# Running all 128 first-matrix expert blocks ahead of the second-matrix blocks, with every low part made on VectorE

## The chip, the cores and the metric

The kernel runs on one core of one Trainium2 chip. The metric is the device time of one execution in microseconds (us), the median of several runs. The engines are TensorE (PE in the profile; PEld is its weight load), VectorE (DVE), ScalarE (ACT), GpSimd (POOL) and SyncE (SP), which here only issues loads.

## The reference

The reference is a two-part network on 256 tokens of width 1024: a convolution layer and a latent-attention layer with their feed-forward parts, and then a block with band attention, an mLSTM branch and a "PEER" expert layer. Only the expert layer matters for the change. It has 128 x 128 experts; for each token and head the 16 best are found from two lists of 128 sub-key scores, and a softmax over their scores gives the gates:

```python
s = jnp.einsum("thpd,hpnd->thpn", q, sub_keys).astype(jnp.float32)
s_top, i_top = lax.top_k(s, PEER_TOPK)
cand = (s_top[:, :, 0, :, None] + s_top[:, :, 1, None, :]).reshape(PEER_BLOCK, PEER_HEADS, PEER_TOPK * PEER_TOPK)
best, ci = lax.top_k(cand, PEER_TOPK)
...
gate = jax.nn.softmax(best, axis=-1)
u = u_exp[e]
v = v_exp[e]
act = jax.nn.gelu(jnp.einsum("thkd,td->thk", u, xb))
return jnp.einsum("thk,thkd->td", (gate * act).astype(xb.dtype), v)
```

## The kernel before, in words

The kernel does not gather experts. It computes the activation of every expert for every token, multiplies it with a gate that is zero where the expert was not chosen, and multiplies the result with the whole second matrix. The weights come as one stream of 522 blocks of 128 x 1024 floats. The last 256 of them (from block p0 on) are the expert layer: 128 blocks of the first matrix, called U blocks here, and 128 of the second, called V blocks. Block i of either kind holds the experts whose first key is i.

Each engine runs its own instructions strictly in the order in which they are written, with semaphores between engines. Every block takes the same way. SyncE loads it into one of three slots (`RING = 3`). ScalarE makes the rounded copy `wh` (`hi`, lines 916 to 921), which waits for the load and for TensorE's last use of the slot, three blocks earlier. VectorE, or GpSimd, makes the low part `wl = raw - wh` (`lo`, lines 1280 to 1284, or lines 437 to 443). TensorE multiplies with 24 matmuls (`three`, lines 458 to 460). `ahead(blk)` makes the part of the block two further on (`LEAD = 2`).

On a U block TensorE runs `features` into `wk`, and ScalarE applies gelu into `acts` (line 1172) and, for blocks that are put off, writes it out to device memory (`put_off`, line 1183). On a V block VectorE multiplies the activation with the gate (line 1783, GpSimd having issued the load that brings the activation back, line 450), ScalarE rounds the product into `ph`, VectorE makes its low part `pl` (line 1787), and TensorE accumulates into `acc`.

While U blocks run, the gates are found. VectorE does the top-16 searches (`top16`, lines 1703 to 1713, 48 of them with 32 over 128 values and 16 over 256) and the decoding of the indices (lines 1729 to 1747). ScalarE takes the exponent (line 1191), TensorE turns the keys (line 847), and ScalarE copies them (line 1196). Then come 64 gate groups of four tokens: VectorE makes eight one-hot tables (`one_hot`, lines 1765 and 1766), TensorE multiplies them (line 858), and ScalarE copies the product into `gates` (line 1205). The tables and the products have two buffers each.

The order of the expert layer before is:

1. U blocks 0 to 47 beside the search; GpSimd makes the low parts of blocks p0+2 to p0+82.
2. U blocks 48 to 80 with two gate groups ahead of each, all 64 groups in 33 U blocks; GpSimd goes on with the low parts, and VectorE has one-hot tables only.
3. V blocks for the first 81, 78 of whose activations come back from device memory; VectorE makes low parts again.
4. The other 47 U and V blocks in pairs.

```python
for k in range(RING):
    for par in range(2):
        gate_group(t * (2 * RING) + (2 * k + par), par)
    early(t * RING + (EARLY_CHOICE + k), k, t + EARLY_CHOICE // RING,
          block_no(p0 + EARLY_CHOICE + k, t))
```

This is ScalarE's loop of step 2; TensorE has the same order, and VectorE has the one-hot tables of the groups one after another.

Of the kernel before, what the change touches and what calls it, by code (L numbers as in the profile page):

```python
# [116 lines left out]
GATE_TAIL = 4  # L117
GATE_TRIPS = (T // 4 - GATE_TAIL) // (2 * RING)
EARLY_CHOICE = 48
EARLY = EARLY_CHOICE + RING * GATE_TRIPS + RING  # L120
assert EARLY % RING == 0 and 2 * RING * GATE_TRIPS + GATE_TAIL == T // 4 and (NK - 2) % RING == 0

# [10 lines left out]
def build(nc, stream, ada, gains, consts, positions, x_in, band_bias, gate_bias, sub_keys, out, put_off):  # L133
    with ExitStack() as ctx:
# [264 lines left out]
        def _(pool):  # L399
# [36 lines left out]
            p0 = FIRST["peer"]  # L436
            pool.wait_ge(lo_ready, p0 + LEAD)
            with pool.Fori(0, EARLY // RING) as t:
                for k in range(RING):
                    blk = block_no(p0 + LEAD + k, t)  # L440
                    s = blk[0] % RING
                    pool.wait_ge(hi_ready, number(blk) + 1)
                    pool.tensor_tensor(wl[:, s], raw[:, s], wh[:, s].bitcast(F32), ALU.subtract).then_inc(lo_ready, 1)  # L443

            for k in range(RING):
                pool.wait_ge(act_sent[k], 16 * (EARLY // RING - 1))
            with pool.Fori(0, EARLY // RING - 1) as t:
                for k in range(RING):
                    pool.wait_ge(w_ready, t * RING + (k + 1))
                    pool.dma_start(acts[:, k], put_off[bass.ds(t * RING + k, 1)].rearrange("a p n -> (a p) n")  # L450
                                   ).then_inc(act_back[k], 16)
# [3 lines left out]
        def _(pe):  # L455
# [382 lines left out]
            with pe.Fori(1, EARLY_CHOICE // RING - 1) as t:  # L838
                for k in range(RING):
                    early(t * RING + k, k, block_no(p0 + k, t))  # L840
            for i in range(EARLY_CHOICE - RING, EARLY_CHOICE):
                if i == EARLY_CHOICE - 1:
                    pe.wait_ge(keys_ready, TB)
                    pe.wait_ge(key_read, 4 * TB)
                    for b in range(TB):
                        for s in range(3):
                            mm = pe.transpose(acc[:, b, s * P:(s + 1) * P], key[:, b, s].rearrange("p h k -> p (h k)"),
                                              const("ident"))
                        mm.then_inc(keys_turned, 1)
                early(i, i % RING, block_no(p0 + i))  # L850

# [10 lines left out]
            def gates_and_early(t, first_trip):  # L862
                for k in range(RING):
                    for par in range(2):
                        gate_group(2 * k + par if first_trip else t * (2 * RING) + (2 * k + par), par)
                    if first_trip:
                        early(EARLY_CHOICE + k, k, block_no(p0 + EARLY_CHOICE + k))
                    else:
                        early(t * RING + (EARLY_CHOICE + k), k, block_no(p0 + EARLY_CHOICE + k, t))

# [3 lines left out]
            for k in range(RING):  # L874
                i = EARLY - RING + k
                for g in range(T // 4 - GATE_TAIL + 2 * k, min(T // 4 - GATE_TAIL + 2 * k + 2, T // 4)):
                    gate_group(g, g % 2)
                early(i, k, block_no(p0 + i))


            def experts_out(blk, i, k, start, stop):
                ready(blk)
                pe.wait_ge(w_lo, i + 1)
# [3 lines left out]
                mm.then_inc(block_used, 1)  # L887

            pe.wait_ge(gates_kept, T // 4)
            for i in range(RING):  # L890
                experts_out(block_no(p0 + EARLY + i), i, i, i == 0, False)
            with pe.Fori(1, EARLY // RING) as t:
                for k in range(RING):
                    experts_out(block_no(p0 + EARLY + k, t), t * RING + k, k, False, False)


            def pair(i, k, blk):

                pe.wait_ge(act_ready, i)
                features(blk, (k + 1) % RING, xh, xl)  # L900
                experts_out(after(blk, 1), i, k, False, False)

            p1 = p0 + 2 * EARLY
            pe.wait_ge(act_ready, EARLY)
            features(block_no(p1), 0, xh, xl)
            pair(EARLY, 0, block_no(p1 + 1))
            with pe.Fori(0, (NK - 2 - EARLY) // RING) as t:
                for k in range(RING):
                    pair(t * RING + (EARLY + 1 + k), (1 + k) % RING, block_no(p1 + 3 + 2 * k, t, 2))
            experts_out(block_no(BLOCKS - 1), NK - 1, (NK - 1) % RING, False, True)  # L910
# [4 lines left out]
        def _(sc_e):  # L915
# [271 lines left out]
            with sc_e.Fori(1, EARLY_CHOICE // RING - 1) as t:  # L1187
                for k in range(RING):
                    early(t * RING + k, k, t, block_no(p0 + k, t))
            sc_e.wait_ge(best_sub, TB)  # L1190
            nc.scalar.activation(key[:, :, 2], best[:], ACT.Exp).then_inc(best_exp, 1)
            for i in range(EARLY_CHOICE - RING, EARLY_CHOICE):
                if i == EARLY_CHOICE - 1:
                    for b in range(TB):
                        sc_e.wait_ge(keys_turned, b + 1)
                        nc.scalar.activation(i_t[:, :, b * P:(b + 1) * P],  # L1196
                                             acc[:, b, 0:3 * P].rearrange("p (s t) -> p s t", s=3), ACT.Copy
                                             ).then_inc(i_ready, 1)
                early(i, i % RING, i // RING, block_no(p0 + i))

            def gate_group(g, par):
                sc_e.wait_ge(hot_used, g + 1)
                at = g * 4
                tok = (gates[:, at:at + 4] if isinstance(g, int) else gates[:, bass.ds(at, 4)]).rearrange("p t k -> p (t k)")
                nc.scalar.activation(tok, acc[:, 2 + par], ACT.Copy).then_inc(gates_kept, 1)

            with sc_e.Fori(0, GATE_TRIPS) as t:
                for k in range(RING):
                    for par in range(2):
                        gate_group(t * (2 * RING) + (2 * k + par), par)  # L1210
                    early(t * RING + (EARLY_CHOICE + k), k, t + EARLY_CHOICE // RING,
                          block_no(p0 + EARLY_CHOICE + k, t))
            for k in range(RING):
                i = EARLY - RING + k
                for g in range(T // 4 - GATE_TAIL + 2 * k, min(T // 4 - GATE_TAIL + 2 * k + 2, T // 4)):
                    gate_group(g, g % 2)
                early(i, k, i // RING, block_no(p0 + i), keep=True)

            def weights_hi(i, k, blk):

                sc_e.wait_ge(w_ready, i + 1)
# [4 lines left out]
            p_out = p0 + EARLY  # L1226
            weights_hi(0, 0, None)
            weights_hi(1, 1, None)
            for i in range(RING):
                ahead(block_no(p_out + i))  # L1230
                weights_hi(i + 2, (i + 2) % RING, block_no(p_out + i - 1) if i >= 1 else None)
            with sc_e.Fori(1, EARLY // RING - 1) as t:
                for k in range(RING):
                    ahead(block_no(p_out + k, t))
                    weights_hi(t * RING + (k + 2), (k + 2) % RING, block_no(p_out + k - 1, t))
            for i in range(EARLY - RING, EARLY):
                ahead(block_no(p_out + i))
                if i + 2 < EARLY:
                    weights_hi(i + 2, (i + 2) % RING, block_no(p_out + i - 1))

            def later(blk, i, k):
                ahead(blk)
                used(blk)
                sc_e.wait_ge(w_ready, i - 2)
                nc.scalar.activation(acts[:, k], wk[:, k, 0:T], ACT.Gelu_apprx_tanh).then_inc(act_ready, 1)  # L1245

            p1 = p0 + 2 * EARLY
            later(block_no(p1), EARLY, 0)

            def pair(i, k, blk):  # L1250

                sc_e.wait_ge(w_ready, i + 1)
                sc_e.wait_ge(block_used, number(blk) - 4)
                nc.scalar.activation(ph[:, k], w32[:], ACT.Copy).then_inc(w_hi, 1)
                later(blk, i + 1, (k + 1) % RING)
                ahead(after(blk, 1))

            pair(EARLY, 0, block_no(p1 + 1))
            with sc_e.Fori(0, (NK - 2 - EARLY) // RING - 1) as t:
                for k in range(RING):  # L1260
# [696 lines left out]
```

## Time and profile before

| what | us |
|---|---|
| median of 3 runs | 1934.66 (1932.61 to 1935.49) |
| span of the profiled execution, first to last instruction | 1927.7 |
| what the median has over that span | 7.0 |
| TensorE busy in the span | 1758.7 (91%) |
| VectorE busy | 1352.2 (70%) |
| ScalarE busy | 859.7 (45%) |
| GpSimd busy | 563.1 (29%) |

The profile gives the span of the profiled execution, and no separate time for what lies around it; the row of 7.0 us is the difference of the two numbers above it. TensorE's mean granted clock over the span is 0.950 of full speed. A row of the timeline has the start, the duration, the engine, the line and operation, what is written from what, and in brackets how long the engine had been idle and who ended that.

### The profile page before, as it was taken

To read this page: it belongs to the slowest core of one execution; us is meant where nothing else is said; L and a number is where in the kernel's file an instruction comes from. 1 tells how busy PE (TensorE), PEld (TensorE's weight loads), DVE (VectorE), ACT (ScalarE), POOL (GpSimd) and SP (SyncE) were. 2 spreads that over 40 slices of the span, in tenths; PEclk is the share of its full clock that TensorE was granted. 3 is DMA by queue.
4 is the path that set the end of the run, shared out by engine and by line. 5 is a ranking of instruction groups with operands and counts; after the bars stand their busy time and mean duration, and the time that the engine had idled before them with its cause. 6 is when DMAs were issued, how large, how long until landed. Compare 5 with 4: busy or idle time off the path is not lost.

```text
span 1927.7 us, 38864 instructions
## 1 busy us (share of the span) xinstructions
PE 1758.7 (91%) x13536; PEld 1699.2 (88%) x13536; DVE 1352.2 (70%) x2329; ACT 859.7 (45%) x1345; POOL 563.1 (29%) x304
## 2 busy tenths in 40 slices
PE   5888999779999997898979999788899999999997
PEld 4787999777889997797879989788899999999997
DVE  5878878764355555766554899999977777566655
ACT  4334434432244444446535544444444444444443
POOL 3999999400000000000000698544431111000000
PEclk9998999886699998998999999999999999999999
DMA  5665777430245552453344566333357777555553
GB/s 175 217 227 196 260 251 255 137 121 33 91 150 183 180 183 86 131 153 111 122 141 155 175 203 217 123 120 111 120 187 232 229 227 226 186 181 186 183 185 109
DMA packets 98298, 325.73 MB, mean 169 GB/s; under 512 B 11776, under 2 KB 22016, under 8 KB 97856
## 3 DMA queue, kind: packets, MB, share of 16 engines
q1 hardware_dynamic: 75600, 275.81, 43.9%
q0 software_dynamic: 10976, 38.02, 6.3%
q10 hardware_dynamic: 11664, 11.12, 1.7%
q8 instruction: 37, 0.61, 0.1%
q14 instruction: 21, 0.17, 0.0%
HBM read 313.63 MB, written 11.27 MB: 169 GB/s over the span
## 4 chain that ended last, share of the span: by engine, by line
PE 63%; DVE 24%; issue 6%; DMA 3%; ACT 3%; DVEq 1%; SPq 0%; ACTq 0%
PE wk L458 11%; PE wk L460 11%; PE wk L459 11%; PE acc L458 8%; PE acc L459 8%; PE acc L460 8%; DVE hot L1765 5%; DMA raw<-stream 3%; DVE hot L1766 2%; DVE wl L1284 2%; PE wk L499 2%; ACT wh L921 1%; PE wk L643 1%; DVE sq L1304 1%; PE wk L698 1%
## 5 line engine op out<-in xcount | busy, mean ns | idle before, releaser
L1284 DVE TENSOR_TENSOR wl<-raw,wh 128x1024 fp32r<-128x1024 f32 x441 | 598.4, 1359 | 290.5 <-ACT wh L921 289.6
L458 PE MATMUL wk<-xh,wh 128*128 128x256 f32 x2432 | 710.8, 292 | 58.9 <-DVE xl L1316 20.9
L921 ACT ACTIVATE wh<-raw 128x1024 fp32r<-128x1024 f32 x522 | 550.9, 1056 | 437.8 <-PE acc L460 228.4
L459 PE MATMUL wk<-xl,wh 128*128 128x256 f32 x2432 | 696.5, 286 | 0.0
L460 PE MATMUL wk<-xh,wl 128*128 128x256 f32 x2432 | 696.0, 286 | 0.0
L458 PEld LDWEIGHTS wk<-xh,wh 128*128 128x128 f32 x2432 | 473.6, 195 | 71.4 <-issue 26.9
L459 PEld LDWEIGHTS wk<-xl,wh 128*128 128x128 f32 x2432 | 475.0, 195 | 0.2
L460 PEld LDWEIGHTS wk<-xh,wl 128*128 128x128 f32 x2432 | 474.2, 195 | 0.0
L443 POOL TENSOR_TENSOR wl<-raw,wh 128x1024 fp32r<-128x1024 f32 x81 | 211.9, 2622 | 688.2 <-ACT wh L921 687.2
L458 PE MATMUL acc<-ph,wh 128*128 128x256 f32 x1024 | 287.4, 281 | 1.4 <-DVE pl L1787 1.4
L460 PE MATMUL acc<-ph,wl 128*128 128x256 f32 x1024 | 287.2, 280 | 0.0
L459 PE MATMUL acc<-pl,wh 128*128 128x256 f32 x1024 | 287.1, 280 | 0.0
L458 PEld LDWEIGHTS acc<-ph,wh 128*128 128x128 f32 x1024 | 193.0, 188 | 1.6 <-issue 1.6
L459 PEld LDWEIGHTS acc<-pl,wh 128*128 128x128 f32 x1024 | 193.1, 189 | 0.0
L460 PEld LDWEIGHTS acc<-ph,wl 128*128 128x128 f32 x1024 | 192.9, 188 | 0.0
L423 POOL TENSOR_SCALAR ada_p<-ada_w,csilu 128x1024 f32<-128x1024 f32 x42 | 157.1, 3739 | 7.1 <-POOL ada_acc L427 5.9
L1765 DVE TENSOR_SCALAR hot<-cst,i_t 128x128 f32<-128x128 f32 x256 | 149.7, 585 | 2.3 <-ACT i_t L1196 2.3
L1783 DVE TENSOR_TENSOR w<-acts,gates 128x256 f32<-128x256 f32 x128 | 81.8, 639 | 73.3 <-ACT acts L1245 50.7
L458 PE MATMUL acc<-hidh,wh 128*128 128x256 f32 x352 | 100.1, 284 | 3.6 <-DVE hidl L1426 3.6
L427 POOL TENSOR_TENSOR ada_acc<-ada_acc,ada_p 128x1024 f32<-128x1024 f32 x42 | 102.2, 2433 | 1.2
L459 PE MATMUL acc<-hidl,wh 128*128 128x256 f32 x352 | 99.6, 283 | 0.0
L460 PE MATMUL acc<-hidh,wl 128*128 128x256 f32 x352 | 99.4, 282 | 0.0
(255 smaller groups left out, 2180.4 us busy)
## 6 DMA issues: line engine op xcount, KB each, us to landing
raw<-stream SPq DMA_DIRECT2D x522, 512.0 KB, 3.4
ada_w<-ada POOLq DMA_DIRECT2D x48, 512.0 KB, 5.3
put_off<-acts ACTq DMA_DIRECT2D x78, 128.0 KB, 1.9
acts<-put_off POOLq DMA_DIRECT2D x78, 128.0 KB, 3.1
bias<-band_bias POOLq DMA_DIRECT2D x1, 1536.0 KB, 6.7
h<-x_in SPq DMA_DIRECT2D x2, 512.0 KB, 6.4
sk<-sub_keys POOLq DMA_DIRECT2D x1, 1024.0 KB, 8.3
out<-sq SPq DMA_DIRECT2D x1, 1024.0 KB, 3.9
```

The costliest lines, as they stand in the source:

```text
L423: pool.tensor_scalar(ada_p[:], ada_w[:, n % 2], csilu[:, k:k + 1], None, ALU.mult).then_inc(ada_scaled, 1)
L427: pool.tensor_tensor(ada_acc[:, part], ada_acc[:, part], ada_p[:], ALU.add).then_inc(ada_added, 1)
L443: pool.tensor_tensor(wl[:, s], raw[:, s], wh[:, s].bitcast(F32), ALU.subtract).then_inc(lo_ready, 1)
L458: pe.matmul(out_ap, a_hi, b_hi, start=start, stop=False, skip_group_check=skip)
L459: pe.matmul(out_ap, a_hi, b_lo, start=False, stop=False, skip_group_check=skip)
L460: return pe.matmul(out_ap, a_lo, b_hi, start=False, stop=stop, skip_group_check=skip)
L499: mm = pe.matmul(wk[:, 3, 0:T], const("ones"), sq[:, c], start=c == 0, stop=c == n - 1)
L921: nc.scalar.activation(wh[:, blk[0] % RING], raw[:, blk[0] % RING], ACT.Copy).then_inc(hi_ready, 1)
L1284: v.tensor_tensor(wl[:, s], raw[:, s], wh[:, s].bitcast(F32), ALU.subtract).then_inc(lo_ready, 1)
L1765: v.tensor_scalar(hot[:, par, 0, j], const("iota"), column(0), column(2), ALU.is_equal, ALU.mult)
L1766: ins = v.tensor_scalar(hot[:, par, 1, j], const("iota"), column(1), None, ALU.is_equal)
L1783: v.tensor_tensor(w32[:], acts[:, k], g, ALU.mult).then_inc(w_ready, 1)
```

## The change

All 128 U blocks run first, then all 128 V blocks. 125 activations are put off to device memory; the last three stay in their buffers, and their V blocks come first. The search runs beside U blocks 0 to 76 in place of 0 to 47. The gate groups run beside U blocks 77 to 124, four groups and three U blocks a trip, 16 trips. GpSimd makes no low part any more: VectorE makes one after each piece of the search, and one ahead of a gate group's tables in three of four. The exponent on ScalarE follows U block 66.

```diff
+CHOICE = 77
+GATE_TRIPS = T // 16
+PUT_OFF = NK - RING
+KEPT = [126, 127, 125]
+EXP_AFTER = 66
...
-            pool.wait_ge(lo_ready, p0 + LEAD)
-            with pool.Fori(0, EARLY // RING) as t:
-                for k in range(RING):
...
-                    pool.wait_ge(hi_ready, number(blk) + 1)
-                    pool.tensor_tensor(wl[:, s], raw[:, s], wh[:, s].bitcast(F32), ALU.subtract).then_inc(lo_ready, 1)
...
+                gate_group(t * 4, 0)
+                gate_group(t * 4 + 1, 1)
+                u_block(0)
+                gate_group(t * 4 + 2, 0)
+                u_block(1)
+                gate_group(t * 4 + 3, 1)
+                u_block(2)
...
+            for i in range(EXP_AFTER // RING * RING, CHOICE):
                 early(i, i % RING, i // RING, block_no(p0 + i))
+                if i == EXP_AFTER:
+                    sc_e.wait_ge(best_sub, TB)
+                    nc.scalar.activation(key[:, :, 2], best[:], ACT.Exp).then_inc(best_exp, 1)
...
                     top16(ks[:, b, s], s2[:], val[:, s], idx[:, s])
+                    next_lo()
...
                 for i in range(PH):
                     top16(cand[:, i], c2[:], best[:, b, i], pick[:, 0, i])
+                    next_lo()
+                    if i % 2:
+                        next_lo()
...
+            while split[0] < CHOICE + LEAD:
+                next_lo()
             dve.wait_ge(i_ready, TB)
...
             one_hot(0, 0)
             one_hot(1, 1)
-            with dve.Fori(1, T // 8) as i:
-                for par in range(2):
-                    one_hot(i * 2 + par, par)
...
+            with dve.Fori(0, GATE_TRIPS - 1) as t:
+                ahead(block_no(p0 + CHOICE, t))
+                one_hot(t * 4 + 2, 0)
+                ahead(block_no(p0 + CHOICE + 1, t))
+                one_hot(t * 4 + 3, 1)
+                ahead(block_no(p0 + CHOICE + 2, t))
+                one_hot(t * 4 + 4, 0)
+                one_hot(t * 4 + 5, 1)
...
+                if isinstance(j, int) and j < RING:
+                    dve.wait_ge(act_ready, NK)
+                    key_1 = KEPT[j]
```

The seven lines from `gate_group(t * 4, 0)` to `u_block(2)` stand alike in TensorE's and ScalarE's programs. How the instructions move is seen at three places.

**The search on VectorE**, between two top-16 searches of the first token half (`wl` is a low part, `ks` the scores). Before:

```order
L1704 MAX val<-ks 128x8
L1705 MAX_INDEX idx<-val,ks 128x8
L1707 MATCH_REPLACE s_120<-val,ks 128x128
L1708 MAX val<-s_120 128x8
L1709 MAX_INDEX idx<-val,s_120 128x8
```

Now:

```order
L1670 MAX val<-ks 128x8
L1671 MAX_INDEX idx<-val,ks 128x8
L1673 MATCH_REPLACE s_120<-val,ks 128x128
L1674 MAX val<-s_120 128x8
L1675 MAX_INDEX idx<-val,s_120 128x8
L1250 TENSOR_TENSOR wl<-raw,wh 128x1024
```

A low part has come behind each search, where GpSimd made it before.

**The gate loop on VectorE**, at the seam of two gate groups (`hot` are the one-hot tables; ISA and REGISTER_ALU are register work). Before:

```order
L1766 ISA
L1766 TENSOR_SCALAR hot<-cst,i_t 128x128
L1765 ISA
L1765 REGISTER_ALU
L1765 TENSOR_SCALAR hot<-cst,i_t 128x128
```

Now, at three of four seams:

```order
L1750 ISA
L1750 TENSOR_SCALAR hot<-cst,i_t 128x128
L1249 REGISTER_ALU
L1250 TENSOR_TENSOR wl<-raw,wh 128x1024
L1749 ISA
L1749 REGISTER_ALU
L1749 TENSOR_SCALAR hot<-cst,i_t 128x128
```

The low part, which waits for ScalarE's `wh` of the same block, has moved in between the tables of one group and those of the next.

**The gate loop on ScalarE**, in the middle of a trip (`gates` is the copy of a gate group, `wh` the rounded copy of the block two ahead, `acts` the gelu). Before:

```order
L1205 ACTIVATE gates<-acc 128x512
L1202 REGISTER_ALU
L1205 ISA
L1205 ACTIVATE gates<-acc 128x512
L921 ACTIVATE wh<-raw 128x1024
L930 REGISTER_ALU
L1172 ACTIVATE acts<-wk 128x256
```

Now:

```order
L1194 ACTIVATE gates<-acc 128x512
L911 ACTIVATE wh<-raw 128x1024
L1168 ISA
L920 REGISTER_ALU
L1162 ACTIVATE acts<-wk 128x256
```

The copy `wh` still stands behind the copy of a gate group; there is one group ahead of it at two of three U blocks of a trip, and two at the first.

## Rows read from the trace of the kernel before

**Rows 1.** Busy by stretch (PE, PEld, DVE, ACT, POOL; clock, DMA): search, then gates.

```profile
1069.50:1221.40 151.90, 137.88 (x1132) 135.88 (x1130) 144.20 (x392) 71.59 (x99) 127.27 (x46) 0.99 0.61 195
1221.40:1408.00 186.60, 161.57 (x1294) 155.27 (x1295) 182.51 (x513) 82.64 (x133) 79.85 (x33) 0.99 0.36 118
```

**Rows 2.** Timeline of the gate stretch, two gate groups and one U block.

```profile
1301.20 2.39 DVE L1765 TENSOR_SCALAR hot<-cst,i_t 128x128 f32<-128x128 f32 x1
...
1303.51 0.27 DVE L1766 TENSOR_SCALAR hot<-cst,i_t 128x128 f32<-128x128 f32 x1
...
1303.71 0.33 DVE L1765 TENSOR_SCALAR hot<-cst,i_t 128x128 f32<-128x128 f32 x1
1303.84 1.16 PE L858 MATMUL acc<-hot 128*128 128x128 f32 x8 [0.76 <-DVE hot L1766]
...
1304.75 0.37 PE L458 MATMUL wk<-xh,wh 128*128 128x256 f32 x1
...
1305.13 0.60 ACT L1205 ACTIVATE gates<-acc 128x512 f32 x1 [1.18 <-PE acc L858]
...
1305.32 0.27 DVE L1766 TENSOR_SCALAR hot<-cst,i_t 128x128 f32<-128x128 f32 x1
...
1305.52 0.33 DVE L1765 TENSOR_SCALAR hot<-cst,i_t 128x128 f32<-128x128 f32 x1
...
1305.63 1.05 ACT L921 ACTIVATE wh<-raw 128x1024 fp32r<-128x1024 f32 x1
```

**Rows 3.** Timeline of a V block: `wh` on ScalarE, low part and next instruction on VectorE.

```profile
1454.63 1.06 ACT L921 ACTIVATE wh<-raw 128x1024 fp32r<-128x1024 f32 x1 [1.48 <-PE acc L460]
...
1455.72 1.23 DVE L1284 TENSOR_TENSOR wl<-raw,wh 128x1024 fp32r<-128x1024 f32 x1 [0.40 <-ACT wh L921]
1456.86 0.42 DVE L1787 TENSOR_TENSOR pl<-w,ph 128x256 fp32r<-128x256 f32 x1
```

**Rows 4.** Timeline of VectorE: starts of successive searches over 128 and 256 values, one decoding step.

```profile
1065.89 0.29 DVE L1704 MAX8 val<-ks 128x8 f32<-128x128 f32 x1
...
1067.60 0.29 DVE L1704 MAX8 val<-ks 128x8 f32<-128x128 f32 x1
...
1181.91 0.43 DVE L1704 MAX8 best<-cand 128x8 f32<-128x256 f32 x1
...
1184.28 0.43 DVE L1704 MAX8 best<-cand 128x8 f32<-128x256 f32 x1
...
1196.73 2.29 DVE L1742 TENSOR_TENSOR eq<-pickf,cst 128x2048 f32<-128x2048 f32 x1
```

**Rows 5.** Gelu starts on ScalarE, where TensorE sets the pace of U blocks.

```profile
1183.11 0.39 ACT L1172 ACTIVATE acts<-wk 128x256 f32<-128x256 f32 x1 [0.50 <-PE wk L460]
...
1185.99 0.39 ACT L1172 ACTIVATE acts<-wk 128x256 f32<-128x256 f32 x1 [0.83 <-PE wk L460]
```

**Rows 6.** First U matmul, first V matmul, last V matmul of TensorE's timeline.

```profile
1069.54 0.36 PE L458 MATMUL wk<-xh,wh 128*128 128x256 f32 x1
...
1414.47 0.36 PE L458 MATMUL acc<-ph,wh 128*128 128x256 f32 x1 [1.43 <-DVE pl L1787]
...
1912.72 0.28 PE L460 MATMUL acc<-ph,wl 128*128 128x256 f32 x1
```

**Rows 7.** From search to gates: table load, exponent, turned keys, first one-hot table.

```profile
1209.93 1.28 ACT L1191 ACT_TABLE_LOAD   x1 [0.67 <-ACT acts L1172]
...
1217.41 0.42 ACT L1191 ACTIVATE key<-best 128x256 f32<-128x256 f32 x1 [6.20 <-DVE best L1747]
...
L847 PE MATMUL acc<-cst,key x6: 421/421/476, 1221.4 to 1222.5; 128*128 128x128 f32 x6
...
1223.61 0.94 DVE L1765 TENSOR_SCALAR hot<-cst,i_t 128x128 f32<-128x128 f32 x1 [2.28 <-ACT i_t L1196]
```

**Rows 8.** Busy time in two short stretches around a stop of TensorE (columns as in Rows 1).

```profile
1212.00:1218.00 6.00, 3.11 (x24) 2.94 (x24) 5.35 (x5) 0.59 (x2) 0.38 (x1) 1.00 0.31 94
1218.00:1224.00 6.00, 2.61 (x12) 2.61 (x13) 3.58 (x7) 5.06 (x8) 4.25 (x2) 0.63 0.30 104
```

More of the change, by code:

```diff
@@ L433, in _, with back @@
             pool.dma_start(gbias[:], gate_bias).then_inc(band_in, 16)
[L436 to L451 removed]
+            for k in range(RING):
+                pool.wait_ge(act_sent[k], 16 * len(range(k, PUT_OFF, RING)))
+            def back(j, k):
+                pool.wait_ge(w_ready, j - (RING - 1))
+                row = put_off[j - RING] if isinstance(j, int) else \
+                    put_off[bass.ds(j - RING, 1)].rearrange("a p n -> (a p) n")
+                pool.dma_start(acts[:, k], row).then_inc(act_back[k], 16)
+            with pool.Fori(1, NK // RING) as t:
+                for k in range(RING):
+                    back(t * RING + k, k)
+            for j in range(NK // RING * RING, NK):
+                back(j, j % RING)
         @block.tensor
@@ L873, in _, with experts_out @@
                 gates_and_early(t, False)
[L874 to L881, printed above, removed]
+            for i in range(NK - RING, NK):
+                early(i, i % RING, block_no(p0 + i))
+            def experts_out(j, k, blk, start, stop):
                 ready(blk)
-                pe.wait_ge(w_lo, i + 1)
+                pe.wait_ge(w_lo, j + 1)
                 for o in range(DC):
@@ L887, in experts_out @@
                 mm.then_inc(block_used, 1)
+            p1 = p0 + NK
             pe.wait_ge(gates_kept, T // 4)
-            for i in range(RING):
-                experts_out(block_no(p0 + EARLY + i), i, i, i == 0, False)
-            with pe.Fori(1, EARLY // RING) as t:
+            for j in range(RING):
+                experts_out(j, j, block_no(p1 + j), j == 0, False)
+            with pe.Fori(1, NK // RING) as t:
                 for k in range(RING):
[L894 to L910, printed above, removed]
+                    experts_out(t * RING + k, k, block_no(p1 + k, t), False, False)
+            for j in range(NK // RING * RING, NK):
+                experts_out(j, j % RING, block_no(p1 + j), False, j == NK - 1)
             norm_sums("final2")
@@ L1219, in weights_hi, with u_block @@
-            def weights_hi(i, k, blk):
-                sc_e.wait_ge(w_ready, i + 1)
+                def u_block(k):
+                    i = CHOICE + k
+                    early(t * RING + i, i % RING, t + i // RING, block_no(p0 + i, t))
+                gate_group(t * 4, 0)
+                gate_group(t * 4 + 1, 1)
+                u_block(0)
+                gate_group(t * 4 + 2, 0)
+                u_block(1)
+                gate_group(t * 4 + 3, 1)
+                u_block(2)
+            for i in range(NK - RING, NK):
+                early(i, i % RING, i // RING, block_no(p0 + i), keep=True)
@@ L1224, in weights_hi @@
                 nc.scalar.activation(ph[:, k], w32[:], ACT.Copy).then_inc(w_hi, 1)
-            p_out = p0 + EARLY
+            p1 = p0 + NK
             weights_hi(0, 0, None)
             weights_hi(1, 1, None)
[L1229 to L1232, printed above, removed]
+            for j in range(RING):
+                ahead(block_no(p1 + j))
+                weights_hi(j + 2, (j + 2) % RING, block_no(p1 + j - 1) if j >= 1 else None)
@@ L1233, in _ @@
+            with sc_e.Fori(1, NK // RING - 1) as t:
                 for k in range(RING):
[L1234 to L1260, printed above, removed]
-                    pair(t * RING + (EARLY + 1 + k), (1 + k) % RING, block_no(p1 + 3 + 2 * k, t, 2))
@@ L1262, in _ @@
-            for i in range(NK - 1 - RING, NK - 1):
-                pair(i, i % RING, block_no(p1 + 1 + 2 * (i - EARLY)))
-            sc_e.wait_ge(w_ready, NK)
-            nc.scalar.activation(ph[:, (NK - 1) % RING], w32[:], ACT.Copy).then_inc(w_hi, 1)
+                    ahead(block_no(p1 + k, t))
+                    weights_hi(t * RING + (k + 2), (k + 2) % RING, block_no(p1 + k - 1, t))
+            for j in range((NK // RING - 1) * RING, NK):
+                ahead(block_no(p1 + j))
+                if j + 2 < NK:
+                    weights_hi(j + 2, (j + 2) % RING, block_no(p1 + j - 1))
@@ new lines, in _, with weigh @@
+            last = p0 + CHOICE + RING * (GATE_TRIPS - 1)
+            ahead(block_no(last))
+            one_hot(T // 4 - 2, 0)
+            ahead(block_no(last + 1))
+            one_hot(T // 4 - 1, 1)
+            for i in range(last + 2, p0 + NK):
+                ahead(block_no(i))
+            dve.wait_ge(gates_kept, T // 4)
+            def weigh(j, k, lap_no):
+                if isinstance(j, int) and j < RING:
+                    dve.wait_ge(act_ready, NK)
+                    key_1 = KEPT[j]
+                else:
+                    dve.wait_ge(act_back[k], 16 * lap_no)
+                    key_1 = j - RING
+                wait(dve, w_hi, j)
+                wait(dve, w_lo, j)
@@ L1798, in _, with expert_out @@
[L1798 to L1806 removed]
+            for j in range(2):
+                weigh(j, j, 0)
+                rest(j, j)
+            p1 = p0 + NK
+            def expert_out(j, k, blk, lap_no):
+                weigh(j + 2, (k + 2) % RING, lap_no)
@@ L1807, in early_out @@
                 ahead(blk)
-                rest(i + 2, (k + 2) % RING)
-            for i in range(RING):
-                early_out(i, i, block_no(p_out + i), (i + 2) // RING)
-            with dve.Fori(1, EARLY // RING - 1) as t:
+                rest(j + 2, (k + 2) % RING)
+            for j in range(RING):
+                expert_out(j, j, block_no(p1 + j), (j + 2) // RING)
+            with dve.Fori(1, NK // RING - 1) as t:
                 for k in range(RING):
-                    early_out(t * RING + k, k, block_no(p_out + k, t), t + (k + 2) // RING)
@@ L1840, in _ @@
+            for j in range((NK // RING - 1) * RING, NK - 2):
+                expert_out(j, j % RING, block_no(p1 + j), (j + 2) // RING)
             used(block_no(BLOCKS - 1))
```

133 lines of the change are left out of this document (42 added, 91 removed).

## The prediction

> **What bounds the kernel now.** I read the stretches first. From the first U block (1069.54) to the first V block (1414.47), 344.9 us, VectorE is the engine with no room: 144.2 of 151.9 us in the search, 182.5 of 186.6 in the gate stretch, while TensorE does 137.9 and 161.6 [rows 1, 6]. In the gate stretch the timeline shows what VectorE is busy with: a table that takes 0.33 us takes 2.39 us while GpSimd makes a low part [rows 2]. From 1414.47 on, TensorE is the bound: 175 blocks end at 1912.72 + 0.28 = 1913.00, so one takes 498.5 / 175 = 2.85 us [rows 6]. 14.7 us of final norm and store follow to the span's end at 1927.7. Times are worked out in this execution, and the median of 1934.66 has 7.0 us over its span. About 0.2% of the time (4 us) is what can be told from no change.
>
> **What is removed.** GpSimd's low parts go, and with them the stops of VectorE. Without a stop a gate group takes 1305.52 - 1303.71 = 1.81 us of VectorE, and its eight tables end 1305.32 + 0.27 - 1303.71 = 1.88 us after the first began [rows 2]. The 47 U blocks that stood between V blocks come forward; TensorE's own work per block stays, so this alone moves nothing.
>
> **The search with 77 U blocks.** VectorE takes 1.71 us for a search over 128 values, 2.37 over 256, 2.29 for one of the large decoding steps [rows 4], and 1456.86 - 1455.72 = 1.14 us from a low part to its next instruction [rows 3]. TensorE takes 2.88 us for a U block where nothing holds it [rows 5]. For each token half:
> - 16 searches with 16 low parts: 16 x (1.71 + 1.14) = 45.6 us on VectorE, 16 x 2.88 = 46.1 on TensorE.
> - 8 searches with 12 low parts: 8 x 2.37 + 12 x 1.14 = 32.6 against 34.6.
> - the seven large steps (one candidate sum, six decoding) with 7 low parts: 7 x (2.29 + 1.14) = 24.0, and some 1.5 us of small steps with one more low part, 2.6; together 26.6 against 8 x 2.88 = 23.0.
>
> So the two engines are within 4 us of each other in a half, and TensorE's pace holds where a ring of three gives cover. I take 77 x 2.88 = 221.8 us and 5 us for the decoding (0 to 7.2 are the bounds: all covered, or the two excesses of 3.6 bare). The exponent puts 1.28 + 0.42 + 1.28 = 3.0 us on ScalarE (one table load of 1.28 before it and one behind it to go back to gelu [rows 7]) ahead of a copy `wh`; ScalarE no longer stands 6.20 us for it [rows 7]. I take 2 us of it (0 to 3). The last of the 77 ends at 1069.5 + 221.8 + 7 = 1298.3. Turned keys to first table take 1223.6 - 1221.4 = 2.2 us [rows 7], and the tables of two groups 1.81 + 1.88, plus 0.06 to TensorE's start (1303.84 after 1303.51 + 0.27 [rows 2]): group 1 starts at 1304.3.
>
> **The gate loop, where the forecast is decided.** The moved low part adds a wait. VectorE makes `wl` of a block between two groups' tables, and it waits for ScalarE's `wh` of that block; on ScalarE this `wh` stands behind the copy of the gate group before, and that copy waits for TensorE's product of the tables that VectorE has just finished. All engines go in order, so the next group's tables can't be begun until the last group has been round three engines. One round, from TensorE's start of a group to its start of the next:
> - product to copy: 1305.13 - 1303.84 = 1.29 us [rows 2]
> - copy to `wh`: 1305.63 - 1305.13 = 0.50 [rows 2]
> - `wh` to low part: 1455.72 - 1454.63 = 1.09 [rows 3]
> - low part to tables: 1.14 [rows 3]
> - eight tables: 1.88, and 0.06 to TensorE [rows 2]
>
> That is 5.96 us. TensorE has 1304.75 - 1303.84 = 0.91 for the group [rows 2] and 2.88 for the U block in that time, 3.79 us: it stands 2.2 us in each round. VectorE has 1.81 + 1.14 = 2.95. A trip is three rounds and one group whose tables follow directly: 3 x 5.96 + 1.81 = 19.7 us. Before, TensorE and ScalarE had the same kind of order, but VectorE had nothing in its queue that waited for ScalarE. Behind the waiting low part stand the tables, and for these TensorE and then ScalarE wait. The loads are not late: a slot's load follows the low part three blocks back. Whether one step of a round is 0.1 longer or shorter behind a register wait, rows can't say; that gives 0.3 us a round and 47 rounds, so 14 us either way.
>
> From group 1 to group 61 are 15 trips, 295.4 us; two rounds more, 11.9, bring group 63 at 1611.6. Its product and U block 124 end at 1615.4, the three last U blocks at 1624.0.
>
> **The V blocks.** The first weight now needs the last gelu, since all three kept ones wait for it: gelu 0.4, product 0.6, rounding and low part 0.4 each, with about 0.7 of gaps: 2.5 us, V begins at 1626.5. 128 blocks x 2.85 = 364.7 us, to 1991.2, and 14.7 of the end: span 2005.9. The 47 more read-backs have the same ring and the same cover as the 78 before, beside which TensorE ran without a stop; I cost them at nothing. Were that cover gone, VectorE's product would be late first.
>
> Against the span: V begins 212.0 us later (1626.5 - 1414.5), and 47 U blocks less behind it give back 498.5 - 364.7 = 133.8. The sum is +78.2 us. With 7.0 us I forecast **2013 us**.
>
> **Rivals.**
> *The busiest engine sets the gate loop.* If the round did not bind, a trip would cost TensorE's work, 3 x 2.88 + 4 x 0.91 = 12.3 us, against 3 x 1.14 + 4 x 1.81 = 10.7 on VectorE. 15 trips save 15 x 7.4 = 111 and the two last rounds 2 x 2.17 = 4: 2013 - 115 = **1898 us**, faster. For it speaks that VectorE is freed of 2.39 - 0.33 = 2.06 us for each low part of GpSimd's [rows 2]. It decides where a round is shorter than 5.96 - 78.2 / 47 = 4.3 us, as it would be if `wh` could be made ahead of the gate copy. Against it: ScalarE stood 6.20 us for the exponent [rows 7] and let nothing pass, with 0.59 us of work in six [rows 8]. The Trainium skill (TensorE: Matmul & The Clock Gate, the lines on engine queue depths) says that ScalarE and VectorE are strict first-in, first-out queues; this rival would need the opposite, and the row agrees with the page.
>
> *The clock falls.* TensorE would stand 37% of each trip. Half speed gives 1.82 for a group and 5.76 for a U block: TensorE sets a trip of 3 x 7.58 + 1.82 = 24.6 us, 15 x 4.9 + 2 x 1.6 = 77 us more: **2090 us**. For it: 2.61 us busy of 6 went with a granted clock of 0.63; against it: 3.11 of 6 just before kept 1.00 [rows 8], and the gate loop would have 3.8 of 6. The Trainium skill (same title, section HAM oscillation) describes a kernel in which TensorE waits between short bursts and each burst starts at 1.2 GHz; by it the sum would be near 2090, by the row 2013. No row here shows stops of 2.2 us in long succession.
>
> *The search is coupled too.* A low part waits for `wh`, a search waits behind the low part. If each of 72 blocks in the search lost 0.4 us so, the time were 2013 + 29 = **2042 us**. The pairs of low parts in a row speak for it, the ring of three against it.
>
> That the change doesn't do what it says is excluded by the order of rows: GpSimd has no low part left.
>
> **How the numbers follow.** The main case has 0.74, the search coupled 0.08, the clock 0.08, the busiest engine 0.08, and 0.02 lies between that and no change. The main case reaches from 1992 to 2032 (14 us of the rounds, 7 of the search). With the third rival, and part of the clock's, the range is 1988 to 2050; outside are the other two. Faster 0.08, same 0.02, slower 0.90.
>
> **What would show it.** Right: from the turned keys to the first V block about 328 us, three rounds of 6.0 us and a short one in each trip of the timeline; VectorE idle before the low parts there, ended by ScalarE's `wh`, about 2 us each; TensorE idle before the gate products, ended by the tables; tables of 0.33 us throughout; V blocks at 2.85 us. Wrong: trips of 12 to 13 us (first rival), or a granted clock well under 1.00 between the search and the V blocks (second), or U blocks at over 3.1 us in the search (third).

## The result, and the profile after

The change makes the kernel slower: 2019.13 us, median of 4 runs (2012.91 to 2022.37), against 1933.63 us for the kernel before (4 runs, 1927.98 to 1935.49). The ratio is 1.0444, with a 95% interval of 1.0421 to 1.0466. The forecast was 2013 us. The profiled execution took 2020.25 us, of which 2018.5 are span. One run of those below, 2017.44 us of the kernel with one seam, had a mean granted clock of 0.811 where its eleven others had 0.940 to 0.944, and is left out of that kernel's numbers.

The head of the page and three of its costlier groups, of the kernel after (what the columns are, the section on the profile before has told; a group ends with its busy time, the mean of one in ns, and the idle time just before it with what ended it):

```profile
span 2018.5 us, 39173 instructions
...
PE 1789.5 (89%) x13536; PEld 1725.5 (85%) x13536; DVE 1349.4 (67%) x2410; ACT 861.3 (43%) x1345; POOL 374.0 (19%) x270
...
L1250 DVE TENSOR_TENSOR wl<-raw,wh 128x1024 fp32r<-128x1024 f32 x522 | 699.9, 1343 | 435.2 <-ACT wh L911 432.0
...
L857 PE MATMUL acc<-hot 128*128 128x128 f32 x512 | 95.6, 352 | 95.9 <-DVE hot L1750 95.8
...
L1194 ACT ACTIVATE gates<-acc 128x512 f32 x64 | 38.3, 598 | 167.8 <-PE acc L857 167.8
```

No engine has become busier than it can be: VectorE, which makes all the low parts now, has 1349.4 us against 1352.2 before. What is new is in the idle times. TensorE stands 95.8 us before gate products until VectorE's tables are there, and ScalarE stands 167.8 us before the copies of those products.

Three stretches of the kernel after: search, gate loop and V blocks, in the order of [rows 1] (PE, PEld, DVE, ACT, POOL; granted clock, DMA share, GB/s):

```profile
1069.00:1296.00 227.00, 224.22 (x1849) 222.19 (x1848) 208.23 (x485) 115.44 (x158) 0.00 (x0) 1.00 0.67 219
1300.00:1600.00 300.00, 215.08 (x1528) 205.09 (x1528) 158.64 (x508) 93.44 (x146) 0.00 (x0) 0.91 0.31 94
1640.00:2000.00 360.00, 360.00 (x3028) 360.00 (x3028) 276.12 (x377) 172.27 (x252) 66.00 (x123) 1.00 0.71 224
```

In the search and beside the V blocks TensorE has hardly a gap. In the gate loop no engine is the bound: TensorE works 215 of 300 us, VectorE 159, ScalarE 93, and the clock is 0.91, where the gate stretch before had 0.99 [rows 1]. This is what a ring of waits looks like.

The waits between 1060 and 1650 us of the kernel after (us in all, times, the longest):

```profile
DVE wl L1250 <- ACT wh L911: 177.3, 69, 5.6
ACT gates L1194 <- PE acc L857: 167.8, 64, 3.8
...
PE acc L857 <- DVE hot L1750: 95.8, 50, 3.1
```

The three close a ring: VectorE's low part waits for ScalarE, ScalarE's copy for TensorE, and TensorE's product for VectorE's tables.

One trip of the loop in the timeline of the kernel after (start, duration, engine, line; in brackets the idle time before and who ended it), to be set beside [rows 2] and [rows 3]:

```profile
1403.16 3.70 PE L857 MATMUL acc<-hot 128*128 128x128 f32 x16 [2.03 <-DVE hot L1750]
...
1405.35 0.60 ACT L1194 ACTIVATE gates<-acc 128x512 f32 x1 [3.79 <-PE acc L857]
...
1407.01 0.60 ACT L1194 ACTIVATE gates<-acc 128x512 f32 x1 [1.06 <-PE acc L857]
...
1411.68 1.16 PE L857 MATMUL acc<-hot 128*128 128x128 f32 x8 [1.94 <-DVE hot L1750]
1412.98 0.60 ACT L1194 ACTIVATE gates<-acc 128x512 f32 x1 [2.82 <-PE acc L857]
1413.47 1.05 ACT L911 ACTIVATE wh<-raw 128x1024 fp32r<-128x1024 f32 x1
1414.56 1.23 DVE L1250 TENSOR_TENSOR wl<-raw,wh 128x1024 fp32r<-128x1024 f32 x1 [2.93 <-ACT wh L911]
...
1417.64 1.16 PE L857 MATMUL acc<-hot 128*128 128x128 f32 x8 [1.94 <-DVE hot L1750]
...
1423.69 3.57 PE L857 MATMUL acc<-hot 128*128 128x128 f32 x15 [2.02 <-DVE hot L1750]
```

From product to product a round takes 1417.64 - 1411.68 = 5.96 us. Its steps: product to copy 1.30, copy to `wh` 0.49, `wh` to low part 1.09, and 3.08 for the low part, the eight tables and the way to TensorE. The trip from 1403.16 to 1423.69 takes 20.53 us. The two products at its start stand out: the first has its copy 1405.35 - 1403.16 = 2.19 us after it began, where the others need 1.30.

The same trip in 6 us pieces, and the start of the V blocks, as stretches of the kernel after (columns as above):

```profile
1403.00:1409.00 6.00, 5.84 (x36) 5.84 (x37) 2.25 (x10) 2.14 (x3) 0.00 (x0) 0.72 0.25 90
1409.00:1415.00 6.00, 4.06 (x35) 3.85 (x34) 3.07 (x10) 1.93 (x3) 0.00 (x0) 1.00 0.36 109
1415.00:1421.00 6.00, 4.06 (x34) 3.86 (x34) 3.07 (x10) 1.93 (x3) 0.00 (x0) 1.00 0.33 109
1636.00:1642.00 6.00, 4.59 (x26) 4.63 (x27) 4.51 (x8) 2.31 (x5) 1.61 (x3) 0.73 0.51 155
```

The granted clock falls once a trip, at the pair of products, and is at its upper level (2.4 GHz) again for the other two rounds. A mean of 0.72 between the levels of 0.5 and 1.0 is a bit over half of that piece at 1.2 GHz.

The stations of the kernel after, from the timeline, which answer to [rows 6] and [rows 7]:

```profile
1068.83 0.36 PE L458 MATMUL wk<-xh,wh 128*128 128x256 f32 x1
...
1296.00 0.82 PE L847 MATMUL acc<-cst,key 128*128 128x128 f32 x6
...
1298.00 0.35 DVE L1749 TENSOR_SCALAR hot<-cst,i_t 128x128 f32<-128x128 f32 x1 [1.41 <-ACT i_t L1187]
...
1301.76 1.65 PE L857 MATMUL acc<-hot 128*128 128x128 f32 x6 [0.50 <-DVE hot L1750]
...
1622.51 1.16 PE L857 MATMUL acc<-hot 128*128 128x128 f32 x8 [1.94 <-DVE hot L1750]
1637.40 0.35 PE L458 MATMUL acc<-ph,wh 128*128 128x256 f32 x1 [2.23 <-DVE pl L1789]
...
2003.43 0.28 PE L460 MATMUL acc<-ph,wl 128*128 128x256 f32 x1
```

| station | forecast | measured | difference |
|---|---|---|---|
| U block 76 ended, keys turned | 1298.3 | 1296.0 | -2.3 |
| product of group 1 | 1304.3 | 1301.76 | -2.5 |
| product of group 63 | 1611.6 | 1622.51 | +10.9 |
| first V block | 1626.5 | 1637.40 | +10.9 |
| V blocks ended | 1991.2 | 2003.71 | +12.5 |
| span | 2005.9 | 2018.5 | +12.6 |
| around the span | 7.0 | 1.75 | -5.3 |
| profiled execution | 2013 | 2020.25 | +7 |

Inside the span the search came 2.5 us early, the gate loop took 13.4 us more than forecast (from -2.5 to +10.9) and the V blocks 1.6 more. The first V block comes 1637.40 - 1414.47 = 222.9 us later than before, and the V stretch gives back 498.5 - 366.3 = 132.2 of it, since 47 U blocks no longer stand in it: 90.7 us remain, which is the difference of the two spans (2018.5 - 1927.7 = 90.8).

### The profile page after: what moved, and what is told of

Its sections match the earlier page's. It is cut to its first block, busy times and chain, and to the rows that moved or that the text cites. A ratio compares the mean times of both kernels' runs of the same rounds, so it can differ in the third digit from the quotient of the medians.

```text
span 2018.5 us, 39173 instructions
## 1 busy us (share of the span) xinstructions
PE 1789.5 (89%) x13536; PEld 1725.5 (85%) x13536; DVE 1349.4 (67%) x2410; ACT 861.3 (43%) x1345; POOL 374.0 (19%) x270
## 4 chain that ended last, share of the span: by engine, by line
PE 67%; DVE 17%; issue 7%; ACT 5%; DMA 2%; DVEq 2%; ACTq 0%; SPq 0%
PE wk L458 11%; PE wk L459 10%; PE wk L460 10%; PE acc L458 8%; PE acc L459 8%; PE acc L460 8%; PE acc L857 5%; DVE wl L1250 4%; ACT wh L911 3%; DVE hot L1749 2%; DVE hot L1750 2%; DMA raw<-stream 2%; PE wk L499 2%; PE wk L643 1%; DVE sq L1270 1%
## 5 line engine op out<-in xcount | busy, mean ns | idle before, releaser
L1250 DVE TENSOR_TENSOR wl<-raw,wh 128x1024 fp32r<-128x1024 f32 x522 | 699.9, 1343 | 435.2 <-ACT wh L911 432.0
L445 POOL DMA_DIRECT2D acts<-put_off x125 | 67.1, 537 | 1408.0 <-DVE w L1785 1404.1
L857 PE MATMUL acc<-hot 128*128 128x128 f32 x512 | 95.6, 352 | 95.9 <-DVE hot L1750 95.8
L857 PEld LDWEIGHTS acc<-hot 128*128 128x128 f32 x512 | 84.9, 253 | 106.8 <-DVE hot L1750 73.4
L1194 ACT ACTIVATE gates<-acc 128x512 f32 x64 | 38.3, 598 | 167.8 <-PE acc L857 167.8
```

What stands on the lines that cost most here:

```text
L445: pool.dma_start(acts[:, k], row).then_inc(act_back[k], 16)
L857: mm = pe.matmul(acc[:, 2 + par, j * P:(j + 1) * P], hot[:, par, 1, j], hot[:, par, 0, j], start=True, stop=True)
L1250: v.tensor_tensor(wl[:, s], raw[:, s], wh[:, s].bitcast(F32), ALU.subtract).then_inc(lo_ready, 1)
```

## The experiments

Theory A is the forecast's: the loop is bound by the round that a low part ahead of the tables closes in VectorE's queue. Theory B puts the loss down to VectorE's amount of work in the gate loop, since GpSimd makes no low part there any more; the place of the low part in the queue wouldn't matter. Theory C puts it into the order of the blocks: 47 more activations that go out and come back, 47 U blocks moved forward. The loop is measured below from the first copy of a gate group to the last; in the kernel after it takes 1623.81 - 1301.41 = 322.4 us. The edits are shown against the kernel after.

**The block order alone.** All 128 U blocks ahead of all V blocks, 125 activations put off; but search, gate groups and GpSimd's low parts as in the kernel before.

```diff
-CHOICE = 77
-GATE_TRIPS = T // 16
+CHOICE = 48
+GATE_TAIL = 4
+GATE_TRIPS = (T // 4 - GATE_TAIL) // (2 * RING)
...
+            with pool.Fori(0, NK // RING) as t:
+                for k in range(RING):
+                    pool_lo(block_no(p0 + LEAD + k, t))
...
                     top16(ks[:, b, s], s2[:], val[:, s], idx[:, s])
-                    next_lo()
```

> Edit: the block order of the change alone (all 128 U blocks, then all V blocks, 125 activations put off), with the search, the gate groups and GpSimd's low parts as before the change (GpSimd makes all 128 of them). Theories A and B expect the time of the kernel before and a few us for the later start of V: 1936 (1928 to 1946). Theory C expects most of the 85 us here: above 1980.

Measured: 1932.43 us (10 runs) against 1932.82 (19 runs), ratio 1.0001 (0.9983 to 1.0018). The order and the 47 activations more cost nothing that can be told. C falls, and with it the block order as a cause: what is left for the loss of some 86 us is how search, gate groups and low parts stand to one another.

**The rounded copy first.** ScalarE makes `wh` ahead of the gate copies, so the low part no longer waits behind the product.

```diff
-                ahead(blk)
+                if copy:
+                    ahead(blk)
...
-                    early(t * RING + i, i % RING, t + i // RING, block_no(p0 + i, t))
+                    early(t * RING + i, i % RING, t + i // RING, block_no(p0 + i, t), copy=False)
...
+                ahead(block_no(p0 + CHOICE, t))
                 gate_group(t * 4, 0)
                 gate_group(t * 4 + 1, 1)
                 u_block(0)
+                ahead(block_no(p0 + CHOICE + 1, t))
                 gate_group(t * 4 + 2, 0)
                 u_block(1)
+                ahead(block_no(p0 + CHOICE + 2, t))
                 gate_group(t * 4 + 3, 1)
                 u_block(2)
```

> Edit: in the gate loop ScalarE makes each rounded copy ahead of the gate group's copy; VectorE and TensorE keep their order. Theory A (the round through three engines: the low part stands ahead of the next tables and waits for a copy that waits for the last group) expects the round to be cut open: the copy then follows the U block three back, the gelu and its DMA issue (about 1.3 us behind the block's end), and low part and tables follow in 1.09 + 1.14 + 1.88 us, 5.5 us from block end to next group where TensorE has 3.8 of work, so a trip of about 14.9 us for 20.5 and a time near 1930 (1910 to 1950). Theory B (VectorE has too much work since GpSimd makes no low part) and theory C (the 47 more put-off activations and the new order of blocks cost the time) expect no change, 2010 to 2025.

Measured: 1935.52 us (10 runs), ratio 1.0018 (1.0001 to 1.0035). The loop takes 237.5 us in place of 322.4, and trips take 14.8 to 15.1 us after the first. The timeline of this kernel shows what is left of the ring:

```profile
1419.16 1.16 PE L857 MATMUL acc<-hot 128*128 128x128 f32 x8
...
1423.22 0.38 ACT L1162 ACTIVATE acts<-wk 128x256 f32<-128x256 f32 x1 [1.47 <-PE wk L460]
...
1424.21 1.06 ACT L911 ACTIVATE wh<-raw 128x1024 fp32r<-128x1024 f32 x1 [0.61 <-ACT acts L1162]
...
1425.30 1.22 DVE L1254 TENSOR_TENSOR wl<-raw,wh 128x1024 fp32r<-128x1024 f32 x1 [0.96 <-ACT wh L911]
```

`wh` stands behind the gelu of the U block before it now, 1424.21 - 1419.16 = 5.05 us after the start of a product, and VectorE's next tables still stand behind the low part that waits for it. The edit shortens the ring; it doesn't open it.

**The tables first.** VectorE makes the next group's tables ahead of each low part. ScalarE and TensorE are as in the kernel after.

```diff
-                ahead(block_no(p0 + CHOICE, t))
                 one_hot(t * 4 + 2, 0)
-                ahead(block_no(p0 + CHOICE + 1, t))
+                ahead(block_no(p0 + CHOICE, t))
                 one_hot(t * 4 + 3, 1)
-                ahead(block_no(p0 + CHOICE + 2, t))
+                ahead(block_no(p0 + CHOICE + 1, t))
                 one_hot(t * 4 + 4, 0)
                 one_hot(t * 4 + 5, 1)
+                ahead(block_no(p0 + CHOICE + 2, t))
...
```

> Edit: in VectorE's gate loop each low part stands behind the tables of the next group in place of ahead of them; nothing else moves, every engine has the same work. Theory A expects no table to wait for ScalarE's copy of the group before, so TensorE's work sets a trip: 12.3 us for 20.5, 16 trips, about 131 us less than 2019: 1890 (1878 to 1910), faster than the kernel before. Theory B expects no change (2010 to 2025), since VectorE has the same work in the same engine. Theory C expects no change.

Measured: 1895.8 us (4 runs, 1884.89 to 1897.5), ratio 0.9802 (0.9761 to 0.9843). The same lines in another order are worth 123 us: the loop takes 194.9 us, a trip after the first 12.2. The loop of this kernel, as a stretch:

```profile
1300.00:1500.00 200.00, 196.34 (x1650) 195.82 (x1649) 174.20 (x560) 100.72 (x160) 0.00 (x0) 0.98 0.50 157
```

and two products of it in the timeline:

```profile
1414.03 1.05 PE L857 MATMUL acc<-hot 128*128 128x128 f32 x8
...
1417.79 1.95 PE L857 MATMUL acc<-hot 128*128 128x128 f32 x16
```

They have no idle time before them, and 1417.79 - 1414.03 = 3.76 us is TensorE's own work for a group and a U block (3.79 in the forecast). Same instructions, same counts; only the place of the waiting one differs. A is shown, and B falls.

**One seam of the three.** As above, but the first low part of a trip stays ahead of its tables.

```diff
                 ahead(block_no(p0 + CHOICE, t))
                 one_hot(t * 4 + 2, 0)
-                ahead(block_no(p0 + CHOICE + 1, t))
                 one_hot(t * 4 + 3, 1)
-                ahead(block_no(p0 + CHOICE + 2, t))
+                ahead(block_no(p0 + CHOICE + 1, t))
                 one_hot(t * 4 + 4, 0)
                 one_hot(t * 4 + 5, 1)
+                ahead(block_no(p0 + CHOICE + 2, t))
...
```

> Edit: the kernel with the tables first, but with the first low part of each trip ahead of the tables again, as in the change; the other two stay behind. Theory A prices a seam: one round of 5.97 us in place of 3.79 us of TensorE's work, 2.2 us a trip, 35 us over 16 trips: 1931 (1920 to 1942). If the loss came only with all three seams together, or the place of the low part were not its cause, 1896 (1888 to 1904).

Measured: 1935.11 us (11 runs), ratio 1.0014 (1.0001 to 1.0026). The loop takes 237.2 us, 42.3 more than with no such seam, where 35 were expected. Of the fifteen trips nine take 14.4 us, 2.2 more than the 12.2 without a seam, and that is the expected price. Five take 15.9 us, and the first 16.4. The granted clock tells them apart, as in these two that follow one another, each from a trip's first copy to the next trip's:

```profile
1409.38:1425.28 15.90, 13.97 (x107) 13.76 (x105) 10.92 (x35) 6.33 (x11) 0.00 (x0) 0.89 0.40 124
1425.28:1439.64 14.36, 12.43 (x106) 12.22 (x105) 10.82 (x35) 6.32 (x11) 0.00 (x0) 1.00 0.43 137
```

It fell in those six trips and stayed at 1.00 in the nine. So 16 x 2.2 = 35 of the 42.3 us are the seam's, and the rest goes with the clock, as far as the trips show. The product behind the remaining seam, in the timeline of this kernel, has the stop of the kernel after, and the next one has none:

```profile
1414.60 1.16 PE L857 MATMUL acc<-hot 128*128 128x128 f32 x8 [1.93 <-DVE hot L1750]
...
1419.95 1.05 PE L857 MATMUL acc<-hot 128*128 128x128 f32 x8
```

One seam has its price by itself.

**GpSimd's low parts in the gate loop alone.** VectorE has tables only there, as before; the search stays as in the change.

```diff
+            with pool.Fori(0, GATE_TRIPS) as t:
+                for k in range(RING):
+                    blk = block_no(p0 + CHOICE + LEAD + k, t)
...
+                    pool.tensor_tensor(wl[:, s], raw[:, s], wh[:, s].bitcast(F32), ALU.subtract).then_inc(lo_ready, 1)
...
-                ahead(block_no(p0 + CHOICE, t))
-                one_hot(t * 4 + 2, 0)
...
+                for q in range(4):
+                    one_hot(t * 4 + 2 + q, q % 2)
```

> Edit: in the gate loop alone GpSimd makes the low parts again, VectorE has tables only; the search and the block order stay as changed. Theory A expects the tables to be free of ScalarE but stopped by GpSimd, 4 x 1.81 + 3 x 2.06 = 13.4 us a trip for 20.5, about 1905 (1890 to 1925), and slower than the kernel with the tables first. Theory B expects the same fall here, but none with the tables first. Theory C expects no change (2010 to 2025).

Measured: 1909.11 us (4 runs), ratio 0.9897 (0.9862 to 0.9931), a trip of 13.57 us, a loop of 213.7. No ring here, but the stops of [rows 2] are back. The timeline of this kernel shows one:

```profile
1401.25 2.44 POOL L444 TENSOR_TENSOR wl<-raw,wh 128x1024 fp32r<-128x1024 f32 x1 [3.51 <-ACT wh L920]
...
1401.37 2.40 DVE L1758 TENSOR_SCALAR hot<-cst,i_t 128x128 f32<-128x128 f32 x1
```

A table of 0.34 us takes 2.40 while GpSimd makes a low part. So freeing VectorE of GpSimd is worth something, 213.7 - 194.9 = 18.8 us of the loop (the medians lie 13.3 us apart), as long as the low parts stand behind the tables.

**The change once more**, unaltered, beside the next one on the same chip:

> Edit: none, the changed kernel once more, as the standard for the next run on the same chip. Every theory expects 2019 (2010 to 2025).

Measured: 2019.24 us (5 runs, 2014.26 to 2021.52), ratio 1.0439 (1.042 to 1.0458). Trips begin at 20.7 us and settle at 20.48, the loop takes 322.4 us, and the clock is 0.91 again.

**The stops filled.** TensorE does four products of constants behind each U block of the loop. They write where nobody reads, and are no part of the computation.

```diff
+            def fill():
+                for j in range(4):
+                    pe.matmul(wk[:, 3, 0:P], const("ident"), const("ones"), start=True, stop=True)
...
                 u_block(0)
+                fill()
                 gate_group(t * 4 + 2, 0)
                 u_block(1)
+                fill()
                 gate_group(t * 4 + 3, 1)
                 u_block(2)
+                fill()
```

> Edit: in the changed kernel's gate loop TensorE does four idle products (identity by ones, into a bank nobody reads) behind each U block, where it stood 2 us for the tables; VectorE and ScalarE are as in the change. They should take 0.91 us, as a gate group does, and so fit into the stop. If the 0.8 us that a trip takes above the forecast's 19.7 come from the fall of the granted clock (1.00 to about 0.72 once a trip), the clock stays at 1.00, trips take 19.7 us and the time falls by 12: 2007. If the 0.8 us come from the loop's turn (registers, branch), trips stay at 20.5 and the time at 2019.

Measured: 2014.5 us (5 runs, 2009.16 to 2016.72), ratio 1.0424 (1.0407 to 1.0441). The stretches of the unaltered copy, and of this one, in that order:

```profile
1300.00:1600.00 300.00, 212.30 (x1503) 202.37 (x1504) 159.60 (x515) 92.69 (x146) 0.00 (x0) 0.91 0.32 95
```

```profile
1300.00:1600.00 300.00, 247.06 (x1930) 235.78 (x1929) 163.79 (x525) 95.74 (x151) 0.00 (x0) 0.97 0.32 98
```

The clock rises from 0.91 to 0.97. Ten of the fifteen trips take 19.71 us, which is the forecast's 19.7, and five take 20.1 to 20.7; the loop falls by 9.6 to 312.8 us. Two trips that follow one another, each from a trip's first product to the next trip's, in this kernel:

```profile
1357.79:1378.06 20.27, 17.46 (x129) 16.71 (x129) 10.93 (x36) 6.38 (x10) 0.00 (x0) 0.92 0.30 98
1378.06:1397.77 19.71, 15.91 (x129) 15.15 (x129) 10.92 (x36) 6.38 (x10) 0.00 (x0) 1.00 0.33 103
```

All five long trips have 0.92, and all ten of 19.71 us have 1.00. In the two profiled executions all of this arrives (spans of 2017.5 and 2007.4). The medians lie only 4.7 us apart, and the ratios' intervals overlap; the expected 2007 was not reached. So the clock is the 0.8 us by which a trip passed its forecast, as the trips show; what it costs over many executions is not settled to better than some 5 us. More of TensorE's work makes the kernel no slower here, since it stands in the ring's shadow.

**The tables first, and the keys turned earlier.** As with the tables first, and the turned keys one U block earlier, with the search's last low part behind the first group's tables.

```diff
             for i in range(CHOICE // RING * RING, CHOICE):
+                if i == CHOICE - 1:
+                    pe.wait_ge(keys_ready, TB)
+                    pe.wait_ge(key_read, 4 * TB)
...
-            while split[0] < CHOICE + LEAD:
+            while split[0] < CHOICE + LEAD - 1:
                 next_lo()
...
             one_hot(0, 0)
+            next_lo()
             one_hot(1, 1)
```

> Edit: the kernel with the tables first, with the turning of the keys one U block earlier on TensorE and ScalarE, so that U block 76 lies between the turned keys and the first gate group, and VectorE's last low part of the search behind the first group's tables. TensorE's stop of 3.1 us ahead of the first gate group should be covered: 1892 (1886 to 1898), and the faster of the two by 2 to 4 us; if that stop is covered elsewhere, 1896.

Measured: 1889.53 us (5 runs, 1884.12 to 1893.94), ratio 0.9779 (0.9762 to 0.9797). It is the fastest kernel of the study, 2.2% under the kernel before. The loop takes 193.5 us, 1.4 less than with the tables first alone. That the earlier keys help beyond the order of the tables is not shown: the two intervals overlap, and the two kernels ran on different chips.

## Why the prediction was right, point by point

- **The mechanism** was the one forecast. The round measured 5.96 us where the working had 5.96, and the steps too: 1.30, 0.49, 1.09 and 3.08 against 1.29, 0.50, 1.09 and 1.14 + 1.88 + 0.06. Moving the low part by one place removed it. That the sum of five rows of the kernel before gave a round which that kernel did not contain rests on VectorE and ScalarE letting nothing pass a waiting instruction; the order of the queue alone moved the time by 123 us.
- **The trip was sized too short**: "3 x 5.96 + 1.81 = 19.7" measured 20.5. The step assumed the clock of [rows 2], near 1.00. The two products at a trip's head ran with the clock down: 2.19 us to the first copy instead of 1.30, so that the next product came 1411.68 - 1403.16 = 8.52 us after the first, where 5.96 + 1.81 = 7.77 was forecast; a further 0.09 is in the last seam (1423.69 - 1417.64 = 6.05). Over group 1 to group 63 this made 320.75 us of the forecast 307.3, so +13.4. That this lies within the 14 us that the working left for the rounds is luck: the cause is the clock, and not the register waits named there. The upper end of the main case, 2032, does not come out of its terms either (2013 + 14 + 7 is 2034); nothing here turns on it.
- **The clock rival** thus came in part: 0.8 us a trip of the 4.9 it would have cost. Before the change [rows 8] showed both outcomes, and it came out between them: of the three bursts of a trip one is slow. The Trainium skill (TensorE: Matmul & The Clock Gate, section HAM oscillation) tells of a kernel in which every burst behind a wait of 3 to 5 us starts at the lower clock. Here, with waits of 2.0 us, one of three does (0.72, 1.00 and 1.00 in the three pieces of a trip), so the case agrees in kind, not in extent.
- **The busiest engine** sets the loop once the round doesn't bind: with the tables first a trip took 12.2 us (12.3 in that rival) and the kernel 1895.8 (1898). Its arithmetic was right, and its condition was not met by the change as written. The round of 4.3 us, at which the change would neither win nor lose, is a trip of 3 x 4.3 + 1.81 = 14.7 us; with the rounded copy first a trip took 14.9 and the kernel came out even (ratio 1.0018).
- **The search** is not coupled. From the first U block to the turned keys it took 1296.0 - 1068.8 = 227.2 us, so 5.4 over 77 x 2.88, where 7 were allowed. VectorE had 208.2 of 227 us to do, and the exponent was not waited for. The third rival didn't occur.
- **The V blocks** took 366.3 us in place of 364.7, 2.862 each; the first piece has a granted clock of 0.73, which by an estimate, (1 - 0.73) x 6 = 1.6 us, is what they took over the forecast; from 1640 on TensorE is busy in all 360 us. The 47 read-backs cost nothing, as forecast, and the block order alone confirms it.
- **"With 7.0 us I forecast 2013"** was wrong as a step. Those 7.0 us were taken for what lies around the span. In 19 runs of the kernel before that show both numbers, the time is 1.61 to 1.72 us over the span. So the profiled execution of before was itself some 5 us faster than the median, and such a difference need not carry over. This error of +5.3 hid part of the +12.6 in the span; without it the forecast would have been 2008. That 2013 came within 7 us is in part luck.

## What to carry to other kernels

In an engine that goes in order, an instruction that waits for a second engine should stand behind, not ahead of, the work for which a third engine waits; otherwise the latencies of all three add up, and every engine shows idle time. Such a round can be added up beforehand from handoffs of the kernel that does not have it yet: product to copy, copy to the next, copy to low part, low part to tables. When work is moved off an engine that is in the way, as GpSimd was here, look at where in the other engine's queue it lands before counting the busy time that it frees.

## What was not expected of the hardware

Beside stops of only 2.0 us, three in 20.5 us, the granted clock comes down once a trip, always at the trip's pair of products, though each of the three stops is as long as the others. The trip settles from 20.7 to 20.48 us within the loop, in both profiled executions of the changed kernel, and with it the time from a trip's first product to its copy, from 1.67 us in the second trip over 2.09 in the fifth to 2.21 or 2.22 from the seventh on, while single groups keep 1.30 throughout. In both, the falls stand 20.48 us apart from the first trip on, while the first trips take longer. So a fall comes 0.9 us after a trip's first product at first and, from the eighth trip on, just ahead of it, and there the trip has the spacing of the falls. Why the falls keep that spacing is open. Idle products in part of each stop kept the clock up in ten trips of fifteen, and these took 19.71 us.
